# Ten split weight buffers and y placed elsewhere within 512 bytes, in a hybrid RG-LRU and attention trunk

### Which function is being tuned?

```
h = rms_norm(x, g);  x = x + mixer(h)          # twice, then a last rms_norm
recurrent: proj = h @ w_in -> xb, gate; xb = conv4(xb)
           r, i = sigmoid(block_diag(xb)); a = exp(8 r log_sigmoid(lam))
           y = scan(a, sqrt(1 - a*a) * i * xb);  out = (y * silu(gate)) @ w_out
attention: proj = h @ w_in -> q, k, v, gate; rotary(q), rotary(k)
           o = softmax(causal(q k^T / sqrt(128))) v; out = (o * silu(gate)) @ w_out
```

### Which lines change?

The gap in front of the weights goes, and a gap tensor of its own stands before each of the ten split buffers. The pairs of slots 0 to 4 then start at 448, 32, 64, 96 and 224 within 512 bytes, high and low part of a slot at the same place. `xt`, which follows the weights, goes from 192 to 224, `gap_h` shrinks so that `hhi` and `hlo` stay at 384, and `gap_y` grows from 32 to 72 columns, which puts `yhi` and `ylo` (and the small tensors behind them) 160 bytes further, at 32. No instruction is added, taken away or reordered.

```diff
+GAPS = {"hi": (80, 24, 8, 8, 32), "lo": (56, 24, 8, 8, 32)}
...
-
-        sb("gap_w", 16)
-        whi = [sb(f"whi{j}", CHUNK, F32R) for j in range(NSPLIT)]
-        wlo = [sb(f"wlo{j}", CHUNK, F32R) for j in range(NSPLIT)]
+        whi, wlo = [], []
+
+        for name, of in (("hi", whi), ("lo", wlo)):
+            for j in range(NSPLIT):
+                sb(f"gap_{name}{j}", GAPS[name][j])
+                of.append(sb(f"w{name}{j}", CHUNK, F32R))
         xt = sb("xt", KT * T)
-        sb("gap_h", 48)
+        sb("gap_h", 40)
         hhi, hlo = sb("hhi", KT * T, F32R), sb("hlo", KT * T, F32R)
...
-        sb("gap_y", 32)
+        sb("gap_y", 72)
         yhi, ylo = sb("yhi", NR * RW, F32R), sb("ylo", NR * RW, F32R)
```

### Where does the old version spend its time?

One profiled execution on the slowest core, in us unless ns is written; L12 is line 12 of the kernel. 1 busy time (PEld: TensorE's weight loads), 2 busy tenths in 40 slices (PEclk: granted clock), 3 DMA queues, 4 the chain that ended last, 5 costly groups with the idle time before them and its releaser, 6 DMA issues.

```text
span 222.7 us, 3990 instructions
## 1 busy us (share of the span) xinstructions
PE 215.3 (97%) x1616; PEld 204.1 (92%) x1616; DVE 167.0 (75%) x230; ACT 138.0 (62%) x214; POOL 14.3 (6%) x38
## 2 busy tenths in 40 slices
PE   7999999999999999999999999999999999999990
PEld 2899999999999999999999999988999999998870
DVE  2796996889978999959487899769436969548422
ACT  5892997999894995824483916924018560185353
POOL 4685000000000000000000000000000000000000
PEclk9999999999999999999999999999999999999997
DMA  6999777840553180059928356580810540000005
GB/s 202 383 404 421 308 277 277 285 168 3 203 202 163 68 312 0 0 146 409 394 93 252 128 188 228 178 353 0 321 59 0 193 187 3 0 0 0 3 0 188
DMA packets 7937, 38.96 MB, mean 175 GB/s; under 512 B 1008, under 2 KB 1136, under 8 KB 4208
## 3 DMA queue, kind: packets, MB, share of 16 engines
q1 hardware_dynamic: 7632, 38.41, 45.7%
q10 hardware_dynamic: 288, 0.31, 0.4%
HBM read 37.66 MB, written 1.05 MB: 174 GB/s over the span
## 4 chain that ended last, share of the span: by engine, by line
PE 59%; ACT 18%; DVE 15%; issue 5%; POOL 0%; DVEq 0%; ACTq 0%; POOLq 0%
PE work L280 43%; PE acc L280 15%; DVE wlo L782 6%; ACT whi L538 5%; ACT sq L608 3%; ACT L546 2%; ACT xc L578 2%; DVE rot L951 1%; DVE hh L866 1%; ACT tr L595 1%; ACT ti L595 1%; DVE gs L844 1%; PE work L450 1%; DVE ylo L871 1%; ACT sq L614 1%
## 5 line engine op out<-in xcount | busy, mean ns | idle before, releaser
L280 PE MATMUL work<-hhi,whi 128*128 128x256 f32 x304 | 87.6, 288 | 0.0
L280 PE MATMUL work<-hlo,whi 128*128 128x256 f32 x304 | 84.8, 279 | 0.0
L280 PE MATMUL work<-hhi,wlo 128*128 128x256 f32 x304 | 84.8, 279 | 0.0
L782 DVE TENSOR_TENSOR wlo<-raw,whi 128x2048 fp32r<-128x2048 f32 (+2 forms) x35 | 70.8, 2043 | 6.0 <-ACT whi L538 5.2
L538 ACT ACTIVATE whi<-raw 128x2048 fp32r<-128x2048 f32 (+2 forms) x35 | 59.2, 1714 | 3.8 <-DMA raw<-w 3.7
L280 PEld LDWEIGHTS work<-hlo,whi 128*128 128x128 f32 x304 | 57.5, 189 | 0.3
L280 PEld LDWEIGHTS work<-hhi,whi 128*128 128x128 f32 x304 | 57.1, 188 | 0.3
L280 PEld LDWEIGHTS work<-hhi,wlo 128*128 128x128 f32 x304 | 57.4, 189 | 0.0
L697 ACT ACTIVATE ix<-work,rtok 128x256 f32<-128x256 f32 x8 | 3.4, 472 | 29.2 <-PE work L280 29.2
L280 PE MATMUL acc<-yhi,whi 128*128 128x256 f32 x64 | 17.9, 280 | 0.3 <-DVE wlo L782 0.3
L280 PE MATMUL work<-whi,hhi 128*128 128x256 f32 x64 | 17.9, 279 | 0.0
(11 more groups left out here) (115 smaller groups left out, 332.5 us busy)
## 6 DMA issues: line engine op xcount, KB each, us to landing
raw<-w SPq DMA_DIRECT2D x29, 1024.0 KB, 5.5
raw<-first SPq DMA_DIRECT2D x8, 256.0 KB, 5.4
rr<-w_r SPq DMA_DIRECT2D x4, 512.0 KB, 5.8
xt<-first SPq DMA_DIRECT2D x4, 256.0 KB, 4.2
raw<-w SPq DMA_DIRECT2D x2, 512.0 KB, 7.0
out_t<-xt SPq DMA_DIRECT2D x3, 256.0 KB, 2.3
sq<-g_last SPq DMA_DIRECT2D x1, 512.0 KB, 4.1
tab<-tables SPq DMA_DIRECT2D x1, 320.0 KB, 6.6
```

The costliest lines, as they stand in the source:

```text
L280: return pe.matmul(o, w_, x_, start=start, stop=stop, skip_group_check=True)
L782: tt(wlo[s][:, piece(n, c)], raw[n % NRAW][:, piece(n, c)], f(whi[s])[:, piece(n, c)], ALU.subtract)\
```

### How fast was the old version?

| | |
|---|---|
| median of 3 runs | 224.88 us (224.36 to 225.2) |
| profiled execution, its own time | 224.62 us |
| span in the profile | 222.7 us |
| TensorE matmul busy | 215.3 us |
| TensorE weight load busy | 204.1 us |
| VectorE busy | 167.0 us |
| ScalarE busy | 138.0 us |
| HBM read | 37.66 MB |
| mean granted TensorE clock | 0.995 |

### What was expected?

The prediction took TensorE, busy 97% of the span, to bound the kernel and summed the matmul pace as unchanged, 224.9 + 0 us. With a slight lean to a gain it gave 224.4 us, range 220.8 to 227.6.

### What happened to the run time?

Slower: a run takes 0.81% more time than it did.

The changed kernel took 226.7 us (median of 5 runs, 225.95 to 226.98), the kernel before beside it 224.46 us (224.21 to 225.2): a ratio of 1.0081, 95% interval 1.005 to 1.0113. The change makes the kernel 0.6 to 0.8% slower.

What follows compares the result with a forecast made beforehand.

Steps and rivals of the forecast that it cites:

- slight lean to a gain: Whole kernel: 224.4 us forecast against a sum of 224.9 + 0 us, since relative places vary now; faster by over 0.5%: 0.37.
- the side that it had given a chance of 0.26: Whole kernel: slower by over 0.5%, chance 0.26, against 0.37 for within 0.5% and 0.37 for faster.
- That TensorE bounds the kernel and only the pace of the matmuls can change: Whole kernel: TensorE busy 97% of the span; 169 us hang on matmul pace, one per cent of it 1.7 us.
- Neither operand pair nor neighbour changes it: Matmuls: h or y with the weights run alike, and the count is 38 in 4 us whether VectorE is at 44% or 97%.
- a fixed part of each matmul: 256-column matmuls: the at most 6.6 ns lost over 106.7 ns is no collision, so it was summed unchanged, + 0 us.
- The 147 us of that term: Three-term products: 1,296 matmuls of 256 columns at 113.3 ns each, start to start.
- The named way to the slower side: Three of five weight pairs and y: odd 32-byte starts cost 2 to 4 ns on some 900 matmuls, 1.8 to 3.6 us.
- The mirror case: Matmuls: the present 192-byte distance itself costs the 6.6 ns; up to 10 us gain, or about 221 us for half on part of the slots.

### Why was the prediction wrong?

The prediction was 224.4 us with a slight lean to a gain; the kernel took 226.7 us, 0.8% more than before, on the side that it had given a chance of 0.26. That this lies inside the stated 220.8 to 227.6 us owes nothing to the sum: the range was wide enough for either sign.

**The cause of the outcome.** The pace of the three-term matmuls depends on where the moving tile and the stationary tile stand to each other within 512 bytes. Before, that distance is 192 bytes in every projection with stationary weights, and such a matmul of 256 columns follows the one before it in 113.3 or 117.8 ns. The change moves it to 352 bytes in slot 1 (119.9 to 120.1 ns in every projection) and to 160 bytes in slot 4 (up to 120.0 ns), and with y at 32 changes it in the output projections (117.8 to 118.9 ns). The mean goes from 115.9 ns to 117.9 ns, over 1,255 gaps 2.5 us, with the wide matmuls 2.7 us, and 1.3 us of that are left at the end. Weights at 32 in every slot, and thus 352 bytes everywhere, brought 120 ns in all those projections and 1.6% by the single runs (medians 227.88 us against 224.86 us); moving weights, h and y together by 32 bytes, which keeps every distance, brought nothing (224.83 us against 225.16 us).

**That TensorE bounds the kernel and only the pace of the matmuls can change** held. The instructions are the same 3990, TensorE is busy 97% of the span in both, and it alone got busier.

**The step that failed: "Neither operand pair nor neighbour changes it", so the loss over one column a cycle looks like "a fixed part of each matmul", and the change was summed as +0 us.** The moved distances made it +2.0 ns per matmul of 256 columns instead, 2.7 us of pace in all. The two pairs compared, h with the weights and y with the weights, both have a distance of 192 bytes. That they ran alike says nothing of other distances; in that trace the suspected variable did not vary among them. The absence of an effect of VectorE and ScalarE, right in itself, was taken to rule out any collision, though the collision may be between TensorE's own two reads.

**The pace itself was read from two fast stretches.** 113.3 ns was taken for the pace of all 1,296 matmuls; the same trace has whole projections at 117.8 ns, among them the first half of the output projection in which it was read, and its mean is 115.9. The 147 us of that term are 150 us. Had the starts of five or six projections been compared, one layout with two paces would have been seen, and with it that something other than the count of columns sets them.

**The named way to the slower side, odd multiples of 32 bytes costing one more access, about 227.5 us,** came near in time with the wrong mechanism. With the weights at five places that are all multiples of 64 bytes the mean is 117.8 ns (225.57 us), and with all these tiles at odd multiples of 32, distances kept, it is as before (224.83 us against 225.16 us). **The mirror case,** in which the distance of 192 bytes is what costs 6.6 ns, named the right variable with the wrong sign: 192 is, with 320 and 448, among the only distances at which 113.3 ns was seen.

**What no term of the sum held is that waits give time back.** 2.7 us of slower matmuls lengthened the stretch from the first three-term matmul to the last matmul by 1.3 us, since TensorE had been early at a few tiles before (a wait of 0.5 us for the probabilities is gone, and two others are shorter by 0.5 and 0.2 us, between starts). With 120.0 ns everywhere it was 3.4 of 5.0 us.

The Trainium skill, page "SBUF — State Buffer", section "A bandwidth-pool intuition that's wrong (but worth ruling out)", lists for TensorE the path of the moving operand and a second, independent read port for the weight loads. These traces differ from that reading in so far as the pace of the pair hangs on the distance between the two tiles; whether the two reads meet in the memory, in the port or elsewhere no run here shows.

**What stays open.** Open is how the 0.6 to 0.8% divide between the weights and y: with only the weights moved and with only y moved the time came out within noise (225.36 and 225.57 us against 225.16 us), while their traces hold 1.4 and 0.8 us. Open is which part of the distance counts: every one at which 113.3 ns was seen leaves 64 when divided by 128, and no kernel tested that by itself. And open is what draws 113.3 or 117.8 ns at one distance: the same kernel swapped them in several projections from one execution to another.

### What carries over to other kernels?

Where TensorE is busy all the time, compare the starts of successive matmuls projection by projection, not their modelled lengths; one layout can hold several paces, and a mean over all of them is the number to sum with. When tiles are moved, work out the distance between the stationary and the moving start for each pair that meets, and treat a pair at a distance that the trace does not contain as unknown, not as unchanged. A slower TensorE stream gives part of its loss back where TensorE was early before, so multiply a pace by its count for the bound, and take off the waits that stand in the chain.

### What did the runs show of the hardware?

- Matmuls of 256 columns in fp32r with a weight load each never ran at one column a cycle (106.7 ns at the granted 2.4 GHz): whole projections took 113.3 ns at best and 120.1 at worst, and which pace one gets depends on the distance between the starts of its two tiles. The 512-column ones ran at 228.8 to 234.7 ns (213.3 at one column a cycle).
- At distances of 192, 320 and 448 bytes two paces occur, 113.3 and 117.8 ns, and one is mostly held through a projection; at 352 bytes it was 119.5 to 120.1 ns in every projection of every trace. As the pace of a projection 113.3 ns was seen only where the distance leaves 64 when divided by 128.
- In two stretches the pace did not follow what the other engines did: in the first trace of before, 113.3 ns held with VectorE at 44% and ScalarE idle and with VectorE at 97%.
- The start of each execution differed by up to 1.4 us (10.9 to 12.3 us from the first matmul to the first three-term one), as the step from 426 to 216 ns between starts, the granted clock going from 1.2 to 2.4 GHz, came 4.4 to 7.3 us into the span. Runs of one kernel spread by as much or more (ten of the changed kernel 225.54 to 227.08 us, thirteen of the kernel before beside it 223.52 to 225.98), and a difference of half a per cent needs many of them.
